# Three edits to the order of work in a two-layer hybrid encoder kernel: when a gate unit's weight chunks are split into halves, and how two sets of small fp32 matmuls are interleaved

## The chip, the cores and the metric

The kernel runs on 1 core of one Trainium2 chip. The metric is the device time of one execution in microseconds (us), the median of several runs. A profile is one execution recorded instruction by instruction; its times count from the start of its span.

## The reference

Two layers (DEPTH = 2) over one sequence of 1024 tokens of width 1024. Per layer, a mixer and then a mixture of experts, each followed by a layer norm of `alpha * x + ...`:

```python
for l in range(DEPTH):
    proj = x @ w_in[l] + b_in[l]
    (fq, fk, fv, ff, rq, rk, rv, rg, hf, hi, hq, hg, mq, gate) = jnp.split(proj, SPLIT_POINTS, axis=-1)
    o_fox = forgetting_attention(_heads(fq), _heads(fk), _heads(fv), ff)
    o_ret = retention(_heads(rq), _heads(rk), _heads(rv), _heads(rg))
    o_hg = hgrn2(_heads(hq), _heads(hi), _heads(hf), _heads(hg), lb_all[l], hgrn_norm_g[l])
    mk, mv = jnp.split(mem @ w_mem_kv[l], 2, axis=-1)
    o_mem = memory_attention(_heads(mq), _heads(mk), _heads(mv))
    branches = jnp.stack([o_fox, o_ret, o_hg, o_mem], axis=2).reshape(B, S, N_BRANCH, BRANCH_W).astype(x.dtype)
    up = jnp.einsum('bsnc,ncd->bsnd', branches, w_branch[l])
    gates = jax.nn.sigmoid(gate.reshape(B, S, N_BRANCH, D))
    mixed = jnp.sum(gates * up, axis=2) @ w_out[l]
    x = _layer_norm(DEEPNORM_ALPHA * x + mixed, ln_g[l, 0], ln_b[l, 0])
    x = _layer_norm(DEEPNORM_ALPHA * x + grouped_moe(x, w_router, b_router, w_e_in[l], w_e_out[l]), ln_g[l, 1], ln_b[l, 1])
```

All branches have 4 heads of 64. In retention and in hgrn2, the output of a chunk is the sum of a term inside the chunk (scores times values) and a term from the carried state (decayed query times state):

```python
o = jnp.einsum('bnhij,bnjhv->bnihv', scores, vc)                                     # retention, inside
o = o + jnp.einsum('bnihd,hi,nbhdv->bnihv', qc, query_decay, states)                 # retention, state
o = jnp.einsum('bhij,bhjv->bhiv', a, vn) + jnp.einsum('bhik,bhkv->bhiv', qn * jnp.exp(b), state)   # hgrn2
```

## The kernel before

Every engine has its own program, and semaphores tie them together; the order of each program is written out by hand. In `at(sem, n)`, n counts within the layer.

Large products are done with both operands split into two fp16 parts, high and low: `product` issues high x high, high x low and low x high, three matmuls of 128x512 (lines L1427 to L1429). Weights come in units. Unit u lies in the slot W[u % 2]. A DMA on SyncE's queue (`load_unit`) brings it as fp32; ScalarE writes the high parts chunk by chunk (`high_parts`, an activation at L607), VectorE the low parts (`low_parts`, a scalar_tensor_tensor at L903, the line of all low parts). The split is done in place: chunk k's fp16 parts are written where raw chunk k - 2 lay, so ScalarE's chunk k waits on `w_lo` for VectorE's chunk k - 2. `unit_loaded(u)` is TensorE's wait for `w_lo` of the unit's last chunk.

The stages of a layer, in order: projections and attention; a retention loop over 8 tiles of 128 tokens, with the projection for HGRN between its parts; the gate stage; the output product and norm; routing; the experts; the final norm.

**The gate stage** has 64 groups g in 16 units (GATE_U = 8 to 23), four groups to a unit. A unit has 5 chunks: 4 of gate weights and 1 of `w_branch`. A group on TensorE (`gate_group`) waits, if g % 4 == 0, for its unit, then for `g_sig` and `g_mul` of two groups earlier; it issues 24 matmuls for the gate logits into PA and 6 for the up product into PB, and counts `g_mm` at their end. ScalarE's `gate_tanh(g)` reads the logits; VectorE's `gate_mul(g)` waits for tanh and for `g_mm` of this group and multiplies (L1108). The four branches follow each other as `place` 0 to 3, 16 groups each: place 0 only writes its product, places 1 and 2 add it with one more instruction (L1111), place 3 adds it (L1113) and then splits the mix into a high part on ScalarE (L730) and a low part on VectorE.

Behind `gate_tanh(g)` stands `next_unit_high(g)`, behind `gate_mul(g)` stands `next_unit_low(g)`: they split chunks of the unit after that of g. Which chunks is what `next_chunks(g)` says. The raw unit must have landed; its DMA was let go when the unit before g's was done.

The HGRN recurrence is laid into the gate stage: a loop over 8 tiles t, with the groups g = 2 + 4t to 5 + 4t between its parts. So the boundary from a group with g % 4 == 3 to the next unit comes between `gate_group(g + 1)` and `gate_group(g + 2)` of the loop, with the four small score products (L1688) in between; groups 34 to 63 follow without HGRN work. After group 63, the output product waits for the mix and for unit OUT_U = 24 (8 chunks), and after its first two 128x512 tiles for unit OUT_U + 1.

**The small products.** In retention, per tile, TensorE does for each head the inner term (L1605: 128x128 weights, 64 columns, into PB with `start=h < 2`), then for each head the state term (L1609: 64 rows, heads alternating between rows 0-63 and 64-127), then the state update (L1614). In HGRN it is the inner term per head (L1696), then for each half c of the tile and each head the state term (L1701: 64 rows and 64 columns). They are fp32 and appear as two instructions each.

Of the kernel before, what the change touches and what calls it, by code (L numbers as in the profile page):

```python
# [24 lines left out]
P = 128  # L25
# [5 lines left out]
H = 4  # L31
# [70 lines left out]
def trunk(nc, x, mem, w_in, b_in, w_mem_kv, hgrn_lb, hgrn_norm_g, w_branch, w_out, ln_g, ln_b,  # L102
          w_router, b_router, w_e_in, w_e_out, consts, chunk_mask, out):
    with ExitStack() as ctx:
# [255 lines left out]
        def gate(g):  # L360
            u, i = GATE_U + g // 4, g % 4
            return u, g // 16, ORDER[g // 16], g // 4 % 4 * 2 + i // 2, i // 2, i % 2

        def next_chunks(g):

            if g // 4 + 1 == GROUPS // 4:
                return (range(0), range(0, 4), range(4, 8), range(0))[g % 4]
            return (range(0), range(0, 3), range(3, 5), range(0))[g % 4]

        def loads(eng, i):  # L370

# [203 lines left out]
        def _(act):  # L575
# [18 lines left out]
            with act.Fori(0, LAYERS) as l:  # L594
                at = lambda s, n: l * per[s.name] + n

                def high_parts(u, chunks=None):

                    slot = u % 2
                    n = w_width(u)  # L600
                    for k in range(5 if GATE_U <= u < OUT_U else 8) if chunks is None else chunks:
                        if k == 0:
                            act.wait_ge(w_ld[slot], at(w_ld[slot], landed_to(u)))
                        if k >= SPARE:

                            act.wait_ge(w_lo, at(w_lo, chunks_to(u) + k - SPARE + 1))
                        nc.scalar.activation(WS[slot][:, k, 0, 0:n], W[slot][:, k + SPARE, 0:n], ACT.Copy, scale=SW  # L607
                                             ).then_inc(w_hi, 1)
# [123 lines left out]

                def next_unit_high(g):

                    if GATE_U + g // 4 + 1 <= OUT_U:
                        high_parts(GATE_U + g // 4 + 1, next_chunks(g))

                gate_tanh(0)
                decays(0)
# [20 lines left out]
                for g in range(PRE + 4 * NT, GROUPS):  # L760
                    if g == PRE + 4 * NT + 1:
                        copy_ot(4 * NT - 1, 2, NT - 1)
                    gate_tanh(g)
                    next_unit_high(g)
                high_parts(OUT_U + 1)


# [105 lines left out]
        def _(v):  # L873
# [37 lines left out]
            with v.Fori(0, LAYERS) as l:  # L911
                at = lambda s, n: l * per[s.name] + n

                def low_parts(u, chunks=None):
                    slot = u % 2
                    n = w_width(u)
                    for k in range(5 if GATE_U <= u < OUT_U else 8) if chunks is None else chunks:
                        v.wait_ge(w_hi, at(w_hi, chunks_to(u) + k + 1))
                        low_part(WS[slot][:, k, 1, 0:n], W[slot][:, k + SPARE, 0:n], SW, WS[slot][:, k, 0, 0:n]
                                 ).then_inc(w_lo, 1)  # L920
# [196 lines left out]
                        v.drain()  # L1117

                def next_unit_low(g):
                    if GATE_U + g // 4 + 1 <= OUT_U:  # L1120
                        low_parts(GATE_U + g // 4 + 1, next_chunks(g))

                gate_mul(0)
                decayed(0)
# [43 lines left out]
                for g in range(PRE + 4 * NT, GROUPS):  # L1168
                    if g == PRE + 4 * NT + 1:
                        low_ot(4 * NT - 1, 2, NT - 1)  # L1170
                    gate_mul(g)
                    next_unit_low(g)
                low_parts(OUT_U + 1)


# [227 lines left out]
        def _(pe):  # L1403
# [18 lines left out]
            with pe.Fori(0, LAYERS) as l:  # L1422
# [162 lines left out]
                for t in range(NT):  # L1585
                    pe.wait_ge(r_rot, at(r_rot, t + 1))
                    for c in range(4):
                        q = nc.tensor.transpose(PC[:, 0, c * P:(c + 1) * P], ROT[:, c * P:(c + 1) * P], ident)
                    q.then_inc(r_tr, 1)
                    project_pair(6, t, 0, 40 + 2 * t)  # L1590
                    if t >= 1:
                        pe.wait_ge(r_on, at(r_on, t))
                        transpose_o(2 * NT + t - 1, ON[:, (t - 1) % 2, :])
                    pe.wait_ge(r_qk, at(r_qk, t + 1))
                    for h in range(H):
                        rows, c = head(0, h)
                        q = mm(PC[:, h % 2, c * P:(c + 1) * P], QKT[rows, (2 + c) * P:(3 + c) * P],
                               QKT[rows, c * P:(c + 1) * P], start=True, stop=True)
                    q.then_inc(r_sc, 1)
                    project_pair(6, t, 1, 41 + 2 * t)  # L1600
                    pe.wait_ge(r_mk, at(r_mk, t + 1))
                    for h in range(H):
                        rows, c = head(0, h)
                        val = RN[:, t, 2 * BW + h * HD:2 * BW + (h + 1) * HD]
                        mm(PB[:, h % 2, c * HD:(c + 1) * HD], STM[:, h * P:(h + 1) * P], val, start=h < 2, stop=False,  # L1605
                           skip_group_check=True)
                    for h in range(H):
                        rows, c = head(0, h)
                        mm(PB[:, h % 2, c * HD:(c + 1) * HD], QDT[rows, c * P:(c + 1) * P], rstate[rows, c, :],  # L1609
                           start=False, stop=True, skip_group_check=True)  # L1610
                    for h in range(H):
                        rows, c = head(0, h)
                        val = RN[:, t, 2 * BW + h * HD:2 * BW + (h + 1) * HD]
                        q = mm(PD[rows, 0, c * HD:(c + 1) * HD], KDC[t % 2][:, h * HD:(h + 1) * HD], val,  # L1614
                               start=True, stop=True)
                    q.then_inc(r_o, 1)
# [40 lines left out]
                for t in range(NT):  # L1657
                    val = HN[:, t, BW:2 * BW]
                    g = PRE + 4 * t
                    pe.wait_ge(h_pr, at(h_pr, t + 1))  # L1660

                    pe.wait_ge(ot_cp, at(ot_cp, 3 * NT + max(t, 1)))
                    for i, src in enumerate((QM, Q2, KM)):
                        for j in range(2):
                            q = nc.tensor.transpose(flat(PC)[:, (2 * i + j) * P:(2 * i + j + 1) * P],
                                                    src[:, j * P:(j + 1) * P], ident)
                    q.then_inc(h_tr, 1)
                    gate_group(g)

                    if t >= 1:  # L1670
                        pe.wait_ge(h_on, at(h_on, t))
                        pe.sem_inc(passed, 1)
                    for c in range(2):
                        rc = slice(c * CH, (c + 1) * CH)
                        for h in range(H):
                            rows, p = head(0, h)
                            q = mm(PD[rows, c, p * HD:(p + 1) * HD], K3[rc, h * HD:(h + 1) * HD],
                                   val[rc, h * HD:(h + 1) * HD], start=True, stop=True)
                    q.then_inc(h_kv, 1)
                    if t + 1 < NT:  # L1680
                        running_sums(t + 1)
                    gate_group(g + 1)
                    pe.wait_ge(h_tc, at(h_tc, t + 1))

                    pe.wait_ge(h_st, at(h_st, t + 1))
                    for h in range(H):
                        rows, p = head(0, h)
                        q = mm(PD[:, h % 2, (p + 1) * P:(p + 2) * P], TKM[rows, p * P:(p + 1) * P],  # L1688
                               TQM[rows, p * P:(p + 1) * P], start=True, stop=True)
                    q.then_inc(h_a, 1)  # L1690
                    gate_group(g + 2)
                    pe.wait_ge(h_am, at(h_am, t + 1))
                    for h in range(H):
                        rows, p = head(0, h)
                        o = PD[:, h % 2, P + p * HD:P + (p + 1) * HD]
                        mm(o, AT[:, h * P:(h + 1) * P], val[:, h * HD:(h + 1) * HD], start=h < 2, stop=False,  # L1696
                           skip_group_check=True)
                    for c in range(2):
                        for h in range(H):
                            rows, p = head(0, h)  # L1700
                            q = mm(PD[c * CH:(c + 1) * CH, h % 2, P + p * HD:P + (p + 1) * HD],  # L1701
                                   TQ2[rows, p * P + c * CH:p * P + (c + 1) * CH], hstate[rows, t % 2, c, p, :],
                                   start=False, stop=c == 1, skip_group_check=True)
                    q.then_inc(h_o, 1)
                    if t >= 1:
                        if t + 1 < NT:
                            pe.wait_ge(h_e, at(h_e, t + 2))
                        transpose_o(3 * NT + t - 1, ON[:, (t - 1) % 2, :], 2)
                    gate_group(g + 3)
# [171 lines left out]
```

## Time and profile before

| | |
|---|---|
| median of 3 runs | 3365.26 us (3365.12 to 3367.06) |
| the profiled execution | 3365.12 us, its span 3363.4 us |
| mean granted clock of TensorE | 0.920 of full |
| PE (matmuls) | 2922.3 us busy, 87% |
| PEld (weight loads, beside PE) | 1584.6 us, 47% |
| DVE (VectorE) | 1580.4 us, 47% |
| ACT (ScalarE) | 1144.5 us, 34% |
| POOL (GpSimd) | 261.8 us, 8% |
| chain that ended last | PE 70%, issue 9%, DVE 5% |

A matmul is pipelined: an fp16 one of 512 columns is recorded as 0.38 us long, and the next one starts 0.215 us after it where the granted clock is 1.00. So starts are to be compared with starts. The granted clock has two levels, 1.00 (2.4 GHz) and 0.50 (1.2 GHz); what lies between is a mean over a stretch.

The timeline merges neighbours of one kind: its columns are start (us), duration of the merged row, engine, line, operation, output<-inputs, active rows*columns (PE), shapes, how many, and in brackets the idle time before it with what ended it.

### The profile page before, as it was taken

Reading aid. Unit: us, or ns where it says so; the run is one execution under the profiler, and the core shown is the slowest. Engines: PE = TensorE matmul, PEld = TensorE weight load, DVE = VectorE, ACT = ScalarE, POOL = GpSimd, SP = SyncE. Lnnn points to the kernel's source line nnn. Section 1 sums busy time; section 2 is a strip of 40 time slices with the busy share of each in tenths; the row PEclk is TensorE's granted clock in tenths of the full one; section 3 lists DMA queues with packets and bytes.
Section 4 is the critical chain, followed back from the end, with each engine's and each line's share of the span. In section 5 each row is a group of like instructions: output and inputs, shape, how many; then the busy total and the mean of one; then the engine's idle time right before and its main releaser. Section 6 shows DMA issues by size and latency. Waiting matters only on the chain.

```text
span 3363.4 us, 46865 instructions
## 1 busy us (share of the span) xinstructions
PE 2922.3 (87%) x15514; PEld 1584.6 (47%) x15515; DVE 1580.4 (47%) x2569; ACT 1144.5 (34%) x1781; POOL 261.8 (8%) x162
## 2 busy tenths in 40 slices
PE   6899899999999379999268998999999992899992
PEld 3456654554444234444134665545544451444441
DVE  3323454344343277656533333643433433577657
ACT  3223403222231066556231234032222300477652
POOL 0000000000003320000400000000000034100005
PEclk8989899999999689999678998999999995999995
DMA  9300101111121288768511001011111214689755
GB/s 365 118 1 1 51 1 48 36 44 48 48 77 68 113 318 341 285 235 312 198 58 63 1 1 51 1 48 48 48 48 48 91 38 163 231 346 366 296 209 169
DMA packets 157045, 422.68 MB, mean 126 GB/s; under 512 B 13956, under 2 KB 59184, under 8 KB 156048
## 3 DMA queue, kind: packets, MB, share of 16 engines
q1 hardware_dynamic: 133408, 328.65, 26.7%
q10 hardware_dynamic: 13552, 55.58, 4.1%
q0 software_dynamic: 9920, 36.29, 3.1%
q8 instruction: 98, 1.61, 0.2%
q14 instruction: 67, 0.55, 0.1%
HBM read 352.31 MB, written 72.35 MB: 126 GB/s over the span
## 4 chain that ended last, share of the span: by engine, by line
PE 70%; issue 9%; DVE 5%; PEld 3%; ACT 3%; DMA 3%; POOL 2%; DVEq 1%; POOLq 1%; SPq 1%; ACTq 0%; PEldq 0%
PE PA L1772 15%; PE PA L1427 10%; PE PA L1428 10%; PE PA L1429 10%; PE PB L1791 8%; PE PC L1408 2%; PE PB L1429 2%; PE PB L1427 2%; PE PB L1428 2%; PE PB L1521 1%; PE PD L1548 1%; POOLq L535 1%; POOL RC L536 1%; PEld PA L1427 1%; PEld PA L1429 1%
## 5 line engine op out<-in xcount | busy, mean ns | idle before, releaser
L1772 PE MATMUL PA<-XT,RA 128*128 128x512 f16 x2304 | 511.5, 382 | 35.8 <-DVE RA L903 32.1
L1427 PE MATMUL PA<-XT,W 128*128 128x512 f16 x1216 | 462.5, 380 | 6.3 <-DVE W L903 5.5
L1428 PE MATMUL PA<-XT,W 128*128 128x512 f16 x1216 | 462.4, 380 | 0.0
L1429 PE MATMUL PA<-XT,W 128*128 128x512 f16 x1216 | 462.2, 380 | 0.0
L1772 PEld LDWEIGHTS PA<-XT,RA 128*128 128x128 f16 x2304 | 226.6, 98 | 303.0 <-issue 41.2
L903 DVE SCALAR_TENSOR_TENSOR XT<-OT,XT 128x1024 f16<-128x1024 f32 x256 | 299.4, 1242 | 105.3 <-ACT XT L794 105.2
L794 ACT ACTIVATE XT<-OT 128x1024 f16<-128x1024 f32 x256 | 247.4, 1043 | 149.0 <-DMA OT<-in_w_e_in_dram 107.2
L903 DVE SCALAR_TENSOR_TENSOR W<-W 128x512 f16<-128x512 f32 (+2 forms) x320 | 199.5, 661 | 174.2 <-ACT W L607 161.3
L1791 PE MATMUL PB<-W,WK 128*128 128x512 f16 x1152 | 260.8, 384 | 8.6 <-DVE W L903 5.8
L726 ACT ACTIVATE WK<-PA,bT 128x512 f32<-128x512 f32 x128 | 88.0, 687 | 494.8 <-PE PA L1429 494.2
L1427 PE MATMUL PA<-W,XT 128*128 128x512 f16 (+1 forms) x640 | 233.8, 365 | 13.6 <-DVE W L903 12.7
L1428 PE MATMUL PA<-W,XT 128*128 128x512 f16 (+1 forms) x640 | 232.9, 364 | 0.0
L1429 PE MATMUL PA<-W,XT 128*128 128x512 f16 (+1 forms) x640 | 232.6, 364 | 0.0
L1108 DVE SCALAR_TENSOR_TENSOR MKV<-WK,PB 128x512 f32<-128x512 f32 x96 | 66.0, 687 | 339.6 <-PE PB L1429 339.6
L607 ACT ACTIVATE W<-W 128x512 f16<-128x512 f32 (+2 forms) x320 | 181.5, 602 | 120.8 <-DVE W L903 64.2
L1427 PEld LDWEIGHTS PA<-XT,W 128*128 128x128 f16 x1216 | 120.6, 99 | 146.2 <-issue 9.6
L1429 PEld LDWEIGHTS PA<-XT,W 128*128 128x128 f16 x1216 | 119.3, 98 | 144.5 <-issue 1.7
L1428 PEld LDWEIGHTS PA<-XT,W 128*128 128x128 f16 x1216 | 119.2, 98 | 135.9 <-issue 1.5
L1791 PEld LDWEIGHTS PB<-W,WK 128*128 128x128 f16 x1152 | 113.8, 99 | 137.4 <-issue 9.0
L903 DVE SCALAR_TENSOR_TENSOR W<-RA,W 128x1024 f16<-128x1024 f32 x128 | 149.8, 1221 | 13.3 <-ACT W L800 12.7
L650 ACT ACTIVATE WK<-WK,nm 128x128 f32<-128x128 f32 (+7 forms) x64 | 49.6, 775 | 303.6 <-DVE nm L981 303.6
L527 POOL TENSOR_TENSOR st<-st,CO 128x4 f32<-128x4 f32 x16 | 16.2, 1011 | 1535.7 <-DVE st L1157 1535.7
(304 smaller groups left out, 4052.0 us busy)
## 6 DMA issues: line engine op xcount, KB each, us to landing
OT<-in_w_e_in_dram SPq DMA_DIRECT2D x256, 512.0 KB, 7.6
RA<-in_w_e_out_dram SPq DMA_DIRECT2D x128, 512.0 KB, 6.4
W<-in_w_in_dram SPq DMA_DIRECT2D x104, 512.0 KB, 4.5
RA<-rows SPq DMA_DIRECT2D x50, 512.0 KB, 5.1
rows<-WK ACTq DMA_DIRECT2D x48, 512.0 KB, 5.7
rows<-RA ACTq DMA_DIRECT2D x1, 16384.0 KB, 58.6
W<-in_w_branch_dram SPq DMA_DIRECT2D x32, 256.0 KB, 4.7
W<-in_w_out_dram SPq DMA_DIRECT2D x16, 512.0 KB, 5.4
```

The source lines that it names most:

```text
L607: nc.scalar.activation(WS[slot][:, k, 0, 0:n], W[slot][:, k + SPARE, 0:n], ACT.Copy, scale=SW).then_inc(w_hi, 1)
L650: nc.scalar.activation(s[:, 0:w], s[:, 0:w], ACT.Exp, bias=nm[:, n % 2, 4:5], accum_out=rs[:, n % 4, 0:1]).then_inc(p_ok, 1)
L726: nc.scalar.activation(TH[g % 2], PA[:, g % 2, :], ACT.Tanh, bias=bT[:, 6 + n * KD + d:7 + n * KD + d], scale=0.5 * UN).then_inc(g_sig, 1)
L794: nc.scalar.activation(EIS[:, 0, k, :], WEI[:, k, :], ACT.Copy, scale=SW).then_inc(ei_hi, 1)
L903: return stt(dst, src, scale, high, ALU.mult, ALU.subtract)
L1108: stt(acc if place == 0 else ups, TH[g % 2], 1.0, up, ALU.add, ALU.mult).then_inc(g_mul, 1)
L1408: q = nc.tensor.transpose(flat(dst)[:, k * P:(k + 1) * P], src[:, k * P:(k + 1) * P], ident)
L1427: mm(dst, lhs(0), rhs(0), start=first, stop=False)
L1428: mm(dst, lhs(0), rhs(1), start=False, stop=False)
L1429: return mm(dst, lhs(1), rhs(0), start=False, stop=last)
L1772: q = mm(PA[:, half, :], ROWS[:, a, k * P:(k + 1) * P], EIS[:, b, k, half * HALF:(half + 1) * HALF], start=k == 0 and a + b == 0, stop=k = ...
L1791: q = mm(PB[:, half, :], HIDS[:, a, k * P:(k + 1) * P], EOS[:, b, k, half * HALF:(half + 1) * HALF], start=k == 0 and a + b == 0, stop=k = ...
```

## The change

1. `next_chunks` is gone. The chunks of the next gate unit were split as (0, 1, 2), (3, 4) behind the groups with g % 4 == 1 and 2; they are now (0, 1), (2, 3), (4) behind g % 4 == 1, 2 and 3.
2. The chunks of unit OUT_U were split as 0-3, 4-7 behind groups 61 and 62; they are now 0-2, 3-5, 6-7 behind groups 61, 62 and 63. ScalarE and VectorE change alike.
3. In retention and in HGRN, each head's inner term is followed at once by its state term(s), where before all inner terms came ahead of all state terms. Every head's inner term now has `start=True`, and retention's leave `skip_group_check` out.

```diff
-        def next_chunks(g):
-
-            if g // 4 + 1 == GROUPS // 4:
-                return (range(0), range(0, 4), range(4, 8), range(0))[g % 4]
-            return (range(0), range(0, 3), range(3, 5), range(0))[g % 4]
-
...
                 def next_unit_high(g):
 
-                    if GATE_U + g // 4 + 1 <= OUT_U:
-                        high_parts(GATE_U + g // 4 + 1, next_chunks(g))
+                    if g % 4 and GATE_U + g // 4 + 1 < OUT_U:
+                        i = 2 * (g % 4 - 1)
+                        high_parts(GATE_U + g // 4 + 1, range(i, min(i + 2, 5)))
...
                     gate_tanh(g)
                     next_unit_high(g)
+                    if g >= GROUPS - 3:
+                        i = 3 * (g - GROUPS + 3)
+                        high_parts(OUT_U, range(i, min(i + 3, 8)))
                 high_parts(OUT_U + 1)
...
                 def next_unit_low(g):
-                    if GATE_U + g // 4 + 1 <= OUT_U:
-                        low_parts(GATE_U + g // 4 + 1, next_chunks(g))
+                    if g % 4 and GATE_U + g // 4 + 1 < OUT_U:
+                        i = 2 * (g % 4 - 1)
+                        low_parts(GATE_U + g // 4 + 1, range(i, min(i + 2, 5)))
...
                     gate_mul(g)
                     next_unit_low(g)
+                    if g >= GROUPS - 3:
+                        i = 3 * (g - GROUPS + 3)
+                        low_parts(OUT_U, range(i, min(i + 3, 8)))
                 low_parts(OUT_U + 1)
...
                         val = RN[:, t, 2 * BW + h * HD:2 * BW + (h + 1) * HD]
-                        mm(PB[:, h % 2, c * HD:(c + 1) * HD], STM[:, h * P:(h + 1) * P], val, start=h < 2, stop=False,
-                           skip_group_check=True)
-                    for h in range(H):
-                        rows, c = head(0, h)
+                        mm(PB[:, h % 2, c * HD:(c + 1) * HD], STM[:, h * P:(h + 1) * P], val, start=True, stop=False)
                         mm(PB[:, h % 2, c * HD:(c + 1) * HD], QDT[rows, c * P:(c + 1) * P], rstate[rows, c, :],
-                           start=False, stop=True, skip_group_check=True)
+                           start=False, stop=True)
...
                         o = PD[:, h % 2, P + p * HD:P + (p + 1) * HD]
-                        mm(o, AT[:, h * P:(h + 1) * P], val[:, h * HD:(h + 1) * HD], start=h < 2, stop=False,
+                        mm(o, AT[:, h * P:(h + 1) * P], val[:, h * HD:(h + 1) * HD], start=True, stop=False,
                            skip_group_check=True)
-                    for c in range(2):
-                        for h in range(H):
-                            rows, p = head(0, h)
+                        for c in range(2):
                             q = mm(PD[c * CH:(c + 1) * CH, h % 2, P + p * HD:P + (p + 1) * HD],
                                    TQ2[rows, p * P + c * CH:p * P + (c + 1) * CH], hstate[rows, t % 2, c, p, :],
                                    start=False, stop=c == 1, skip_group_check=True)
```

## Rows read from the trace of the kernel before

**Rows 1.** Windows, TensorE: stretch, its length, busy (instructions), granted clock, DMA share, GB/s.
```profile
428.00:535.00 107.00, 106.64 (x665) 1.00 0.05 14
553.00:1002.80 449.80, 449.80 (x2418) 1.00 0.15 46
```

**Rows 2.** Timeline, TensorE, a unit boundary inside the HGRN loop.
```profile
576.43 0.38 PE L1429 MATMUL PB<-OT,W 128*128 128x512 f16 x1
...
577.39 0.39 PE L1427 MATMUL PA<-XT,W 128*128 128x512 f16 x1
```

**Rows 3.** Timeline, VectorE: groups of place 0 and of place 2.
```profile
560.99 0.69 DVE L1108 SCALAR_TENSOR_TENSOR RA<-WK,PB 128x512 f32<-128x512 f32 x1 [3.88 <-PE PB L1429]
561.84 2.08 DVE L903 SCALAR_TENSOR_TENSOR W<-W 128x512 f16<-128x512 f32 x3 [0.16 <-issue]
...
576.92 0.69 DVE L1108 SCALAR_TENSOR_TENSOR RA<-WK,PB 128x512 f32<-128x512 f32 x1 [3.94 <-PE PB L1429]
...
886.37 0.69 DVE L1108 SCALAR_TENSOR_TENSOR MKV<-WK,PB 128x512 f32<-128x512 f32 x1 [5.00 <-PE PB L1429]
...
887.76 2.07 DVE L903 SCALAR_TENSOR_TENSOR W<-W 128x512 f16<-128x512 f32 x3
```

**Rows 4.** Timeline, VectorE, a group of place 3.
```profile
996.45 0.69 DVE L1108 SCALAR_TENSOR_TENSOR MKV<-WK,PB 128x512 f32<-128x512 f32 x1 [0.77 <-PE PB L1429]
...
999.47 2.68 DVE L903 SCALAR_TENSOR_TENSOR W<-W 128x512 f16<-128x512 f32 x4 [0.16 <-issue]
```

**Rows 5.** Timeline, TensorE and VectorE, from group 63 into the output product.
```profile
1002.44 0.38 PE L1429 MATMUL PB<-OT,W 128*128 128x512 f16 x1
1006.01 0.39 PE L1427 MATMUL PA<-W,RA 128*128 128x512 f16 x1 [3.19 <-DVE RA L903]
...
1017.16 0.39 PE L1427 MATMUL PA<-W,RA 128*128 128x512 f16 x1 [0.61 <-DVE W L903]
...
1005.09 0.69 DVE L903 SCALAR_TENSOR_TENSOR RA<-MKV,RA 128x512 f16<-128x512 f32 x1 [0.69 <-ACT RA L730]
1011.64 5.46 DVE L903 SCALAR_TENSOR_TENSOR W<-W 128x512 f16<-128x512 f32 x8 [5.86 <-ACT W L607]
```

**Rows 6.** Timeline, TensorE, small products; a narrow window cuts a merged row.
```profile
436.53 1.00 PE L1605 MATMUL PB<-RA,WK 128*128 128x64 f32 x8
...
437.25 0.28 PE L1605 MATMUL PB<-RA,WK 128*128 128x64 f32 x1
437.46 0.44 PE L1609 MATMUL PB<-rstate,WK 64*128 64x64 f32 x4
...
437.62 0.50 PE L1609 MATMUL PB<-rstate,WK 64*128 64x64 f32 x6
438.05 0.28 PE L1614 MATMUL PD<-RA,WK 128*64 128x64 f32 x2
...
437.84 0.28 PE L1609 MATMUL PB<-rstate,WK 64*128 64x64 f32 x2
...
583.87 1.00 PE L1696 MATMUL PD<-RC,WK 128*128 128x64 f32 x8
584.80 0.47 PE L1701 MATMUL PD<-hstate,WK 64*64 64x64 f32 x16
...
584.91 0.37 PE L1701 MATMUL PD<-hstate,WK 64*64 64x64 f32 x12
...
585.06 0.22 PE L1701 MATMUL PD<-hstate,WK 64*64 64x64 f32 x1
585.21 0.39 PE L1427 MATMUL PA<-XT,W 128*128 128x512 f16 x1
```

**Rows 7.** Windows and, last, timeline of TensorE: the clock behind two pauses.
```profile
1006.00:1014.00 8.00, 7.99 (x37) 1.00 1.04 387
1213.70:1219.50 5.80, 5.80 (x14) 0.50 1.03 386
...
1213.69 8.62 PE L1772 MATMUL PA<-XT,RA 128*128 128x512 f16 x26 [3.67 <-DVE XT L903]
```

## The prediction

> **What bounds the kernel now.** I read the page's shares first: TensorE is the only engine near full. Which stages it fills is in the windows, and there the change lies: in the retention loop and in the gate stage TensorE has matmul work in all but 0.4 us of the whole stretch, at granted clock 1.00 [rows 1]. So in these two stages nothing that ScalarE, VectorE or a DMA does earlier can bring the end forward, and everything that makes TensorE pause, or spreads its own instructions, comes out at the end in full. Next I read the timelines at the places the diff touches: a unit boundary of the gate stage (TensorE [rows 2], VectorE [rows 3, 4]), the end of the stage [rows 5], and the small fp32 products that are reordered [rows 6]. Last, how the clock took pauses of several lengths [rows 5, 7]. Both layers run the same code, so all is counted for one layer and doubled.
>
> **The last weight chunk of a unit.** Before, VectorE writes chunks 0 to 2 of the next unit behind `gate_mul` of the group with g % 4 == 1 and chunks 3, 4 behind that with g % 4 == 2, a whole group ahead of the boundary. After, the split is 0-1, 2-3 and 4, and chunk 4 comes behind `gate_mul(g)` with g % 4 == 3. That instruction waits on `g_mm`, the end of this very group on TensorE, and the next thing TensorE wants is `unit_loaded(u)`, which waits for chunk 4. So at each of the 15 boundaries of a layer TensorE now waits for: VectorE's evictions of the group, one low part, and the wake-up. Queued behind TensorE's wait is all of the next group; nobody else suffers before that.
>
> Let s be the start of a group's last matmul. VectorE's stt starts at s + 0.49 (576.43 to 576.92) [rows 2, 3]. From the stt to a low part that follows it: 0.85 us where the group only writes its product (place 0; 560.99 to 561.84), 1.39 where a tensor_tensor adds it (places 1, 2; 886.37 to 887.76) [rows 3], 3.02 where the mix is also split between ScalarE and VectorE (place 3; 996.45 to 999.47) [rows 4]. One low part is 0.69 (2.08 for 3) [rows 3]. Wake-up: 0.06 us (1017.10 to 1017.16) or, with two more wait instructions behind the one that ends last, 0.23 (1005.78 to 1006.01) [rows 5]; here one more follows, so I take 0.15 and keep both ends. ScalarE's high part of chunk 4 is no term: its tanh needs only the first 24 of 30 matmuls, it no longer stops for `w_lo`, and in place 3 it comes just behind the high mix part, as it did ahead of the low part at 999.47.
>
> Without the wait TensorE starts the next group at s + 0.96 inside the HGRN loop, where four small products (L1688) lie between (576.43 to 577.39) [rows 2], and at s + 0.22 outside it. The pauses added:
> - place 0, 4 boundaries (after groups 3, 7, 11, 15): 0.49 + 0.85 + 0.69 + 0.15 - 0.96 = 1.22
> - place 1, 4 (19 to 31): 0.49 + 1.39 + 0.69 + 0.15 - 0.96 = 1.76
> - place 2, 4 (35 to 47), no small products in between: 2.72 - 0.22 = 2.50
> - place 3, 3 (51, 55, 59): 0.49 + 3.02 + 0.69 + 0.15 - 0.22 = 4.13
>
> The unit OUT_U is split 0-2, 3-5, 6-7 over groups 61 to 63, so two low parts (1.34, from 2.68 for 4 [rows 4]) stand behind the last mix part. TensorE restarts after group 63 at 1002.44 + 0.49 + 3.02 + 1.34 + 0.15 = 1007.44 and not at 1006.01, 1.43 later. But it stops again before the third output tile for unit OUT_U + 1, whose chunks hang on a DMA and are low at 1017.10 whatever happens [rows 5]; 48 matmuls at 0.216 from 1007.44 end at 1017.8, so 0.64 remains.
> Sum: 4 x 1.22 + 4 x 1.76 + 4 x 2.50 + 3 x 4.13 + 0.64 = 34.95 a layer, **+69.9 us** (67 to 72 with the ends of the wake-up).
>
> What the smoother split gives: ScalarE no longer stands idle for `w_lo` between chunks 1 and 2, and VectorE's bursts shrink from three chunks to two. TensorE had no idle time in the stage [rows 1], so it is worth 0; a gain is bounded by the 0.0 us it idles there.
>
> **The reordered small products.** Counts don't change: 8 full (128x128) instructions and then 8 or 16 tiled ones, 16 times in all (8 per layer) in each loop. The order does: retention went full x8, tiled x8, and goes full x2, tiled x2 four times; HGRN goes full x2, 64x64 x4 four times. Each change of shape is a longer step from one start to the next than a step within a shape [rows 6]: full to tiled 0.21 (437.25 to 437.46), 64x128 to another shape 0.21 (437.84 to 438.05), 64x64 to full 0.15 (585.06 to 585.21), and the first step within a shape after a change 0.16 (437.46 to 437.62) or, for 64x64 tiles that load half the columns, 0.11 (584.80 to 584.91). The first full pair follows f16 work without a change; its step I take at 0.06, about half of a usual 0.10 (436.53 to 437.25 in 7 steps), as its weights are loaded ahead.
> - Retention: 0.06 + 3 x 0.16 (full pairs) + 4 x 0.21 + 4 x 0.16 (tiled pairs) + 4 x 0.21 = 2.86, against 1.52 now (436.53 to 438.05): +1.34. The tiled pair of one head no longer has the other head's row half beside it.
> - HGRN: 0.06 + 0.48 + 0.84 + 4 x 0.11 + 4 x 0.15 = 2.42, against 1.34 (583.87 to 585.21): +1.08. I let the two column halves of one head run beside each other.
> Times 16: 21.4 + 17.3 = **+38.7 us**. Bounds: if those halves don't overlap, 3 steps of 0.11 for 1, 4 x 0.12 more each, +8; if a change cost no more than any other step, retention would be 16 x 0.11 = 1.8, its pairs no longer side by side, and HGRN what it is, together +5. I take the measured steps, since every change in the trace shows them.
> The Trainium skill speaks against this edit (TensorEngine Tiling (Array Packing), Key Properties): a change of tiling mode, not of tile, drains the engine. The trace agrees, 0.21 against 0.10 [rows 6]; by the rule each pass pays for 8 changes where it had 2, which is the +38.7, and without it the +5. The same section lets different tiles work in parallel, by which the HGRN halves overlap; the other case would be the +8.
>
> **The clock.** A pause of 3.19 us at the end of the gate stage left the clock at 1.00 [rows 5, 7]. One of 3.67 was followed by 5.8 us at the half level (0.50), in which 14 matmuls ran and not 27: 2.7 us lost [rows 7]. After, each place-3 boundary is a pause of 4.13 + 0.22 - 0.38 = 3.97, and the end of the stage is one of 3.19 + 1.43 = 4.62. I take all 8 as costing 2.7 each, **+21.6 us**; below, 0; above, the 8 place-2 pauses of 2.34 too, +21.6 more. That a pause shorter than the unharmed 3.19 does harm is unlikely.
>
> **Sum.** 69.9 + 38.7 + 21.6 = +130.2 on the profiled execution's 3365.1 us (span 3363.4), 0.1 under the median of the runs: 3495.
>
> **Rivals.**
> - The clock holds through 4 us pauses: nothing between 3.19 and 3.67 is seen in the trace, and only one pause of 3.67. +108.6: 3474. Chance 0.17.
> - The clock falls at shorter pauses as well: +152: 3517. Against it, the 3.19 row. 0.07.
> - The changes of shape are nearly free, because the four heads' accumulations are handed on in a better order: 69.9 + 5 + 21.6: 3462. Against it, every step in [rows 6]. 0.08.
> - A wait takes more: with retention's r_on or HGRN's h_on chain late besides. Both have a whole projection or group (over 5 us) between, so at most the sum above with +8: 3503, counted with the forecast.
> - The other side: not slower. Chunk 4 would have to be low before TensorE wants it, from s + 0.22 (or 0.96) on, when VectorE can't have begun the eviction ahead of it (s + 0.49). Only if TensorE had waited on VectorE in the stage before would the shorter bursts pay, and the reordered products would have to run as a finer mix of full and tiled work, hiding the tiled 0.59 and 0.41 us of each pass behind the full ones: 16 x 1.0 = -16, 3349. It decides if a change of shape costs nothing and nothing waits at a boundary. 0.02.
> - That the edit changes nothing (chunk 4 hidden anyway, orders equally long): 0.01.
>
> **Numbers.** The forecast with its bounds (3484 to 3508) has 0.65. Predicted 3495. The range 3455 to 3515 takes in the clock that holds and the cheap changes of shape, and leaves out the widest clock case and the faster one. A change of 0.2% (7 us) is about what can be told from none here: slower 0.97, same 0.01, faster 0.02.
>
> **What would show it.** In the page after, the gate stage's PE line gets waits of L1427 on DVE W L903, 15 a layer, of 1.2 to 4.1 us, where now there are none; the retention loop grows by 10.7 us a layer with no new wait; PEclk shows dips behind groups 51, 55, 59 and 63. I am wrong if those waits are absent or there are fewer than 30, if a pass of the small products keeps its 1.5 and 1.3 us, or if time shows up in the expert stage, which I leave alone.

## The result and the profile after

The changed kernel took 3505.16 us (median of 4 runs, 3500.70 to 3505.61) beside 3366.16 for the kernel before (4 runs, 3365.12 to 3367.57): ratio 1.041, 95% interval 1.0392 to 1.0428. That is +139.0 us; the prediction said +130 and 3495. The profiled execution took 3507.59 us.

Where the time went is read from the same four stretches of layer 0 in both kernels: the retention loop, the gate stage up to group 33, the gate stage from group 34, and the output product. First the windows of the changed kernel (columns as in [rows 1]):
```profile
439.40:553.70 114.30, 113.87 (x628) 0.96 0.06 18
571.00:846.60 275.60, 264.38 (x1517) 1.00 0.12 39
846.60:1072.50 225.90, 204.81 (x904) 0.95 0.14 45
1072.50:1097.10 24.60, 20.12 (x82) 0.86 0.46 172
```
The same windows of the kernel before, between the same instructions:
```profile
436.50:535.50 99.00, 98.54 (x627) 1.00 0.05 16
551.80:808.00 256.20, 255.49 (x1517) 1.00 0.13 42
808.00:1002.50 194.50, 194.50 (x904) 1.00 0.16 52
1002.50:1023.90 21.40, 17.59 (x82) 1.00 0.54 197
```
The counts of matmuls agree (within one), so it is the same work in more time: +15.3, +19.4, +31.4 and +3.2 us, 69.3 in layer 0, 138.6 if layer 1 does the same. The two profiled executions differ by 142.5 us. Laid side by side matmul by matmul, the four stretches cost 70.3 us in layer 0 and 70.1 in layer 1; 2.9 us had arisen ahead of the first retention loop, where nothing was changed, and everything else, the experts included, gives back 0.8. In the second and third stretch TensorE is now idle for 11.2 and 21.1 us where it had 0.7 and 0.0. In the first it is idle for 0.4 us, as before, but its clock is below 1.00.

The boundaries. Timeline of TensorE in the changed kernel, after groups 3 (place 0), 19 (place 1), 35 (place 2), 51 (place 3) and 63:
```profile
594.70 0.38 PE L1431 MATMUL PB<-OT,W 128*128 128x512 f16 x1
...
596.87 0.39 PE L1429 MATMUL PA<-XT,W 128*128 128x512 f16 x1 [1.14 <-DVE W L901]
...
730.92 0.39 PE L1429 MATMUL PA<-XT,W 128*128 128x512 f16 x1 [1.66 <-DVE W L901]
...
862.36 0.39 PE L1429 MATMUL PA<-XT,W 128*128 128x512 f16 x1 [2.31 <-DVE W L901]
...
980.90 0.60 PE L1429 MATMUL PA<-XT,W 128*128 128x512 f16 x1 [3.95 <-DVE W L901]
...
1077.33 0.61 PE L1429 MATMUL PA<-W,RA 128*128 128x512 f16 x1 [4.48 <-DVE W L901]
```
Each names the low part of the weights (L901 in this kernel) as what ended the idle time. From the last matmul of group 3 to the next group it is 2.17 us, where [rows 2] show 0.96. The list of TensorE's waits in layer 0's gate stage has one row, 15 times, once for each boundary:
```profile
PE PA L1429 <- DVE W L901: 32.3, 15, 4.0
```
VectorE at a place-3 boundary, beside [rows 4]: eviction, sum, low mix part, and behind them chunk 4, alone and last:
```profile
977.05 0.69 DVE L1106 SCALAR_TENSOR_TENSOR MKV<-WK,PB 128x512 f32<-128x512 f32 x1 [1.81 <-PE PB L1431]
977.83 0.69 DVE L1111 TENSOR_TENSOR MKV<-RA,MKV 128x512 f32<-128x512 f32 x1
979.22 0.69 DVE L901 SCALAR_TENSOR_TENSOR RA<-MKV,RA 128x512 f16<-128x512 f32 x1 [0.70 <-ACT RA L724]
980.08 0.69 DVE L901 SCALAR_TENSOR_TENSOR W<-W 128x512 f16<-128x512 f32 x1 [0.16 <-issue]
```
It ends at 980.77 and TensorE starts at 980.90.

The small products, beside [rows 6]: one pass of retention (L1607 full, L1608 tiled, up to the state update L1613) and one of HGRN (L1695 full, L1698 tiled):
```profile
439.45 0.33 PE L1607 MATMUL PB<-RA,WK 128*128 128x64 f32 x2
439.72 0.43 PE L1608 MATMUL PB<-rstate,WK 64*128 64x64 f32 x2
440.08 0.43 PE L1607 MATMUL PB<-RA,WK 128*128 128x64 f32 x2
440.44 0.43 PE L1608 MATMUL PB<-rstate,WK 64*128 64x64 f32 x2
...
442.26 0.45 PE L1613 MATMUL PD<-RA,WK 128*64 128x64 f32 x8
...
603.35 0.33 PE L1695 MATMUL PD<-RC,WK 128*128 128x64 f32 x2
603.61 0.33 PE L1698 MATMUL PD<-hstate,WK 64*64 64x64 f32 x4
603.87 0.43 PE L1695 MATMUL PD<-RC,WK 128*128 128x64 f32 x2
...
605.75 0.39 PE L1429 MATMUL PA<-XT,W 128*128 128x512 f16 x1
```
439.45 to 442.26 is 2.81 us where it was 1.52; 603.35 to 605.75 is 2.40 where it was 1.34. No row of either pass names a wait: nobody keeps the engine, its own changes of shape take the time.

The clock, by windows of TensorE in the changed kernel: 3 us behind each of the four place-2 pauses, then behind the three place-3 pauses and the one of group 63, and last two stretches inside the retention loop, where no pause is near:
```profile
862.50:865.50 3.00, 3.00 (x15) 1.00 1.04 355
891.80:894.80 3.00, 3.00 (x9) 0.50 0.70 234
921.00:924.00 3.00, 3.00 (x15) 1.00 1.02 348
949.80:952.80 3.00, 3.00 (x9) 0.50 0.84 287
981.00:984.00 3.00, 3.00 (x8) 0.54 0.44 143
1012.50:1015.50 3.00, 3.00 (x8) 0.50 0.43 139
1045.30:1048.30 3.00, 3.00 (x8) 0.50 0.99 367
1077.50:1080.50 3.00, 3.00 (x8) 0.50 1.01 384
...
458.20:461.50 3.30, 3.30 (x9) 0.50 0.00 0
519.60:522.90 3.30, 3.30 (x11) 0.50 0.00 0
```
All four long pauses are followed by the half level (1.2 GHz), as are two of the four of 2.31 us, and the retention loop falls to it without any.

### The profile page after: what moved, and what is told of

It is laid out like the page before. It is cut to its first block, busy times and chain, and to the rows that moved or that the text cites. A ratio compares the mean times of both kernels' runs of the same rounds, so it can differ in the third digit from the quotient of the medians.

```text
span 3505.9 us, 46865 instructions
## 1 busy us (share of the span) xinstructions
PE 3003.2 (86%) x15514; PEld 1622.2 (46%) x15515; DVE 1577.7 (45%) x2569; ACT 1142.4 (33%) x1781; POOL 260.9 (7%) x162
## 4 chain that ended last, share of the span: by engine, by line
PE 71%; issue 9%; DVE 7%; DMA 3%; PEld 2%; ACT 2%; POOL 2%; DVEq 1%; POOLq 1%; SPq 1%; PEldq 0%; ACTq 0%
PE PA L1769 14%; PE PA L1429 10%; PE PA L1430 10%; PE PA L1431 10%; PE PB L1788 7%; PE PC L1410 2%; PE PB L1431 2%; PE PB L1429 2%; PE PB L1430 2%; PE PB L1523 1%; DVE W L901 1%; DMA W<-in_w_in_dram 1%; PE PD L1550 1%; POOLq L529 1%; POOL RC L530 1%
## 5 line engine op out<-in xcount | busy, mean ns | idle before, releaser
L1429 PE MATMUL PA<-XT,W 128*128 128x512 f16 x1216 | 471.0, 387 | 70.9 <-DVE W L901 70.2
L1431 PE MATMUL PA<-XT,W 128*128 128x512 f16 x1216 | 470.3, 387 | 0.0
L1430 PE MATMUL PA<-XT,W 128*128 128x512 f16 x1216 | 470.1, 387 | 0.0
L901 DVE SCALAR_TENSOR_TENSOR XT<-OT,XT 128x1024 f16<-128x1024 f32 x256 | 300.4, 1244 | 105.5 <-ACT XT L792 105.4
L901 DVE SCALAR_TENSOR_TENSOR W<-W 128x512 f16<-128x512 f32 (+2 forms) x320 | 199.4, 660 | 174.0 <-ACT W L601 162.0
L1429 PE MATMUL PA<-W,XT 128*128 128x512 f16 (+1 forms) x640 | 238.0, 372 | 14.0 <-DVE W L901 13.1
L1430 PE MATMUL PA<-W,XT 128*128 128x512 f16 (+1 forms) x640 | 237.2, 371 | 0.0
L1431 PE MATMUL PA<-W,XT 128*128 128x512 f16 (+1 forms) x640 | 236.1, 369 | 0.0
L901 DVE SCALAR_TENSOR_TENSOR W<-RA,W 128x1024 f16<-128x1024 f32 x128 | 149.0, 1218 | 11.6 <-ACT W L798 11.4
```

Of the source, the lines that this page charges most:

```text
L901: return stt(dst, src, scale, high, ALU.mult, ALU.subtract)
L1429: mm(dst, lhs(0), rhs(0), start=first, stop=False)
L1430: mm(dst, lhs(0), rhs(1), start=False, stop=False)
L1431: return mm(dst, lhs(1), rhs(0), start=False, stop=last)
```

## The experiments

All are compared with the kernel before, run on the same chips; the times of before were 3365.4 to 3365.7 us in them. The theory: the cost has two independent causes, TensorE asking at a boundary for a chunk that VectorE can't yet have made, and changes of the array's shape; the clock adds to both. The rivals: the smaller bursts are themselves what counts, the reorder costs nothing, or the clock dips come from somewhere else.

| run | us (range) | ratio, 95% interval | change |
|---|---|---|---|
| split_only | 3455.45 (3452.74 to 3457.77) | 1.0269 (1.0252 to 1.0286) | +90.0 |
| order_only | 3412.64 (3409.21 to 3414.10) | 1.0142 (1.0125 to 1.0159) | +47.2 |
| order_retention | 3396.97 (3393.95 to 3401.36) | 1.0095 (1.0078 to 1.0112) | +31.5 |
| chunk4_early | 3365.58 (3362.27 to 3367.88) | 0.9999 (0.9990 to 1.0009) | +0.2 |
| order_pairs | 3375.28 (3372.47 to 3376.16) | 1.0026 (1.0015 to 1.0037) | +9.6 |
| late_place2 | 3395.20 (3393.03 to 3398.10) | 1.0090 (1.0073 to 1.0107) | +29.5 |
| late_place3 | 3402.69 (3400.59 to 3402.86) | 1.0110 (1.0093 to 1.0127) | +37.0 |
| late_out | 3367.60 (3366.36 to 3369.97) | 1.0007 (0.9997 to 1.0016) | +1.9 |
| split_chunk_waits | 3367.45 (3365.07 to 3369.78) | 1.0006 (0.9997 to 1.0016) | +1.7 |
| before_chunk_waits | 3347.45 (3345.80 to 3350.47) | 0.9944 (0.9931 to 0.9958) | -18.3 |

**split_only**, the change without its third part:
```diff
-                        mm(..., STM[:, h * P:(h + 1) * P], val, start=True, stop=False)
+                        mm(..., STM[:, h * P:(h + 1) * P], val, start=h < 2, stop=False, skip_group_check=True)
+                    for h in range(H):
+                        rows, c = head(0, h)
                         mm(..., QDT[rows, c * P:(c + 1) * P], rstate[rows, c, :], ...)
```
(and HGRN's alike).

> The change with both orders of the small products put back, so that only the late chunks remain. My sum: the pauses of the prediction, 69.9 us, and a clock cost between 0 and 22 us: +70 to +92 over the kernel before, 3436 to 3458, and the retention loop as long as before (98.7 us from its first small product to its last) with the clock at 1.00 in it. Rival (the order is most of the cost, the late chunk is mostly hidden by the small products of the loop): under +50.

+90.0, within. The retention loop is what it was and the gate stage has all of the loss. Its windows, TensorE:
```profile
435.20:534.10 98.90, 98.53 (x627) 1.00 0.05 15
550.20:1044.60 494.40, 461.35 (x2420) 0.98 0.13 42
```

**order_only**, the third part alone, on the kernel before.

> The kernel before with both orders of the small products changed and the chunks split as before. My sum of steps: +38.7 us; what the retention loop adds beyond it (it grew by 15.3 us and not 10.7 in layer 0 of the changed kernel) would come from short spells of the half clock, so +38.7 to +50: 3405 to 3416. Rival (a change of shape costs nearly nothing, the growth there came from another state of the run): +5 or less.

+47.2: the two parts add up, 90.0 + 47.2 = 137.2 of 139.0, within the intervals.

**order_retention**, of that only retention's.

> The kernel before with only retention's order changed. By steps 16 x 1.34 = +21.4 us; if the spells of the half clock in the retention loop come from this order, 5 us a layer more: +31, 3397, and the windows of the retention loop show a granted clock under 1.00. Rival (the spells come from somewhere else, for instance the pauses of the gate stage in the layer ahead): +21, and the clock at 1.00 in the loop of layer 0, which has no gate stage ahead of it.

+31.5, which leaves 15.7 for HGRN's order. That is a difference of two medians with intervals of some 6 us each way; the traces are sharper. From the start of the gate stage to the first output matmul the kernel before takes 453.46 us (552.55 to 1006.01) and order_only 461.99 (565.31 to 1027.30): 8.5 more, just the 8 x 1.06 of the steps. The retention loop, which in layer 0 has no gate stage ahead of it, has the low clock here too, and the gate stage behind it has none:
```profile
438.70:553.00 114.30, 113.89 (x628) 0.95 0.06 18
570.00:1020.00 450.00, 450.00 (x2420) 1.00 0.15 46
```
The dips belong to retention's new order. 16 x 1.28 = 20.5 us are steps, and the other 11 come with the half clock, nearly all of them in the loop, which is 15.3 us longer in each layer for 10.2 of steps. How many dips the same code gets isn't fixed: layer 0's loop has three here and one in order_only, where it grows by 12.4 us only.

**chunk4_early**: the first burst is two chunks, as in the change, but chunk 4 stays a group ahead:
```diff
-            return (range(0), range(0, 3), range(3, 5), range(0))[g % 4]
+            return (range(0), range(0, 2), range(2, 5), range(0))[g % 4]
```

> The kernel before with the gate chunks split as 0-1 and 2-3-4, so the smoother first half of the split but chunk 4 still one group ahead of the boundary. If the group behind which chunk 4 stands is the cause, no pause appears and the time is that of the kernel before, 3366 within 3 us, with no wait of TensorE on a low part at a boundary. Rival (the smaller first burst is itself what counts, for better or worse): over 0.2% away from 3366, a gain if ScalarE's shorter waits reach TensorE.

No difference, and no wait on a low part in the gate stage. The size of the bursts makes no difference that these runs can tell; the group behind which the last chunk stands does.

**order_pairs**, half of the third part (calls shortened):
```diff
+                    for h0 in (0, 2):
+                        for h in (h0, h0 + 1):
                             mm(inner term of h, start=True)
+                        for h in (h0, h0 + 1):
                             mm(state term of h)
```

> The kernel before with both orders changed half way: two heads' inner terms, then these two heads' state terms, twice. If each change of shape costs its measured step and two heads' tiles again run side by side, retention's pass goes from 1.52 to 1.82 us and HGRN's from 1.34 to 1.60, +9 us in all: 3374, to 3384 if the retention loop still falls to the half clock. Rival (the cost is the loss of the side-by-side row halves and not the changes of shape): retention 1.5, HGRN 1.3, no cost.

+9.6. Retention's pass is 439.19 to 440.99, 1.80 us, and HGRN's 1.62; the loop has no clock dip:
```profile
439.19 0.55 PE L1606 MATMUL PB<-RA,WK 128*128 128x64 f32 x4
439.67 0.44 PE L1610 MATMUL PB<-rstate,WK 64*128 64x64 f32 x4
440.04 0.66 PE L1606 MATMUL PB<-RA,WK 128*128 128x64 f32 x4
440.62 0.44 PE L1610 MATMUL PB<-rstate,WK 64*128 64x64 f32 x4
440.99 0.39 PE L1615 MATMUL PD<-RA,WK 128*64 128x64 f32 x6
```
And its retention loop as a window:
```profile
439.10:540.40 101.30, 100.90 (x628) 1.00 0.06 16
```
The rival falls: two heads' tiles run side by side again, and the two added changes of shape still cost 0.28 us a pass. The lost neighbour, the other head's tiled product that ran beside in the other row half, is a small part of the rest. In the changed kernel one head's tiled pair takes 0.36 us to the next full product (439.72 to 440.08), 0.21 of it the change; the four steps of 0.15 that remain stand beside 0.38 us for all steps within the tiled products before [rows 6], so 0.2 of retention's 1.29. `start=True` for every head, which came with the new order, stands in order_pairs as well, so it is worth no more than that run's 0.28.

**late_place2** and **late_place3**, chunk 4 late for a part of the groups only; **late_out**, only unit OUT_U split over 61 to 63:
```diff
+            if 32 <= g < 48:      # late_place3: 48 <= g < 60
+                return (range(0), range(0, 2), range(2, 4), range(4, 5))[g % 4]
...
-                return (range(0), range(0, 4), range(4, 8), range(0))[g % 4]
+                return (range(0), range(0, 3), range(3, 6), range(6, 8))[g % 4]
```

> The kernel before with chunk 4 late only in groups 32 to 47: 8 pauses of 2.31 us where TensorE went on before, 2.47 us of delay each. Delay alone: +19.8 us, 3385. In the changed kernel 3 of these 8 pauses were followed by 3.4 us at the half clock, 1.7 us each: +25, 3390. Rival (the pauses of place 3 alone bring the half clock): +20 exactly, granted clock 1.00 in the whole gate stage.

+29.5 (the changed kernel's profile has 4 such dips behind its 8 pauses, not the 3 this expectation says). The pauses are the expected ones; the other 9.7 us, more than was expected, are with the clock: 5 of the 8 pauses have a dip behind them, two in layer 0 and three in layer 1. TensorE in windows from a 2.31 us pause on:
```profile
878.60:881.00 2.40, 0.09 (x2) 1.00 0.40 91
881.20:884.60 3.40, 3.40 (x10) 0.53 0.90 303
884.80:888.20 3.40, 3.40 (x17) 1.00 0.00 0
```
10 matmuls in 3.4 us at the half level and 17 in the next 3.4. The rival, that only the pauses of place 3 bring the half level, is out.

> The kernel before with chunk 4 late only in groups 48 to 59: 6 pauses of 3.95 us, 4.11 us of delay each. Delay alone: +24.7, 3390. With the half clock behind each for 3.4 or 6.8 us: 1.7 to 2.9 us each, +35 to +42, 3400 to 3407.

+37.0: 24.7 of delay and 12.3 with the clock. The old pause of 3.19 us at the end of the stage, from 1022.1 on in this kernel, is followed by a dip here, in both layers:
```profile
1025.60:1028.60 3.00, 3.00 (x8) 0.50 1.04 389
```

> The kernel before with unit OUT_U split 0-2, 3-5, 6-7 and all else as before. The restart after group 63 is 1.3 us later, of which 0.6 us a layer is left behind the wait for unit OUT_U + 1, and the pause becomes 4.48 us and is followed by the half clock for up to 6.8 us, 2.7 us lost: +6.6, 3372. Rival (the clock holds, as it does behind the 3.19 us pause): +1.2, not to be told from 3365.

+1.9, from no change not to be told (interval 0.9997 to 1.0016). The pause was 4.48 us as expected. The time alone can't decide for the rival, and the trace decides against it: the half level follows the pause in both layers, but for half of the 6.8 us that the term had at most, so the term was too high.
```profile
1008.40:1011.60 3.20, 3.20 (x9) 0.50 1.05 407
1011.80:1015.00 3.20, 3.20 (x16) 1.00 1.02 380
```

**split_chunk_waits**: the late split stays, but TensorE asks for a chunk where it reads it. This is split_only and:
```diff
+                def chunk_loaded(u, k):
+                    pe.wait_ge(w_lo, at(w_lo, chunks_to(u) + k + 1))
...
-                    if g % 4 == 0:
-                        unit_loaded(u)
                     pe.wait_ge(g_sig, at(g_sig, g + 1))
                     for k in range(KD):
+                        if g % 4 == 0 and k % 2 == 0:
+                            chunk_loaded(u, k // 2)
...
                     pe.wait_ge(g_mul, at(g_mul, g + 1))
+                    if g % 4 == 0:
+                        chunk_loaded(u, 4)
```
and the same for the two output units, at each k of their first tile.

> The late split of the changed kernel with both orders put back (as in the run of the split alone, +90 us), but TensorE asks for each chunk only where it first reads it: chunks 0 to 3 in the logits product, chunk 4 ahead of the up product, 24 matmuls (5.2 us) into the group, and likewise chunk by chunk for units OUT_U and OUT_U + 1. If the cost is only that TensorE asks for chunk 4 before VectorE can have made it, all pauses at the boundaries go, and the half clock with them: 3365, or 1 to 2 us less from the wait for OUT_U + 1. Rival (VectorE or ScalarE falls behind with the late chunk and other waits take the place): over +10.

+1.7 instead of +90. VectorE makes chunk 4 just as late, and TensorE wants it 24 matmuls later. The retention loop and the gate stage:
```profile
438.00:537.00 99.00, 98.22 (x625) 1.00 0.06 17
549.50:1005.30 455.80, 452.01 (x2420) 1.00 0.14 46
```
The idle time of the second row is one wait at the start of the stage, for ScalarE. TensorE no longer waits for the whole unit ahead of its first group (2.77 us in the kernel before), gets to this point sooner and stands there 3.79 us where it stood 0.71; a dip follows:
```profile
PE PC L1655 <- ACT BR L706: 3.8, 1, 3.8
555.20:558.40 3.20, 3.20 (x12) 0.50 0.00 0
```
The expectation had all of the half clock gone; this one is new and makes the gate stage 1.7 us longer than before in each layer. Even so the loss was never VectorE's work, nor its order as such, but the pair of late work and an early question.

**before_chunk_waits**: the same in the kernel before, and for every projection's first use of a unit:
```diff
-                def project(j, n, lhs, rhs):
+                def project(j, n, lhs, rhs, new=None):
                     bank_free(j)
                     for k in range(KD):
+                        if new is not None:
+                            chunk_loaded(new, k)
```

> The kernel before with every weight unit waited for chunk by chunk at its first use. In the gate stage nothing changes. Ahead of units 0 and 1 TensorE idles 6 to 18 us, the last 4 to 5 of them for the low parts of chunks 1 to 7, one each 0.7 us; it could begin behind chunk 0 and keep up. Up to 4.4 us for each of 4 such waits and 0.6 for OUT_U + 1, twice: -10 to -19 us, 3347 to 3356. Rival (the spared idle time only means more matmuls at the half clock, which follows such an idle stretch anyway): under 5 us gained.

-18.3, within, and faster than both kernels; the rival is out. That nothing changes in the gate stage was wrong: it is 1.7 us longer a layer, as in split_chunk_waits. The first product of layer 0 starts at 41.23 behind 13.22 us of idle time:
```profile
41.23 0.40 PE L1427 MATMUL PA<-RA,W 128*128 128x256 f16 x1 [13.22 <-DVE W L903]
```
In the kernel before it is 45.92 and 17.88:
```profile
45.92 0.39 PE L1427 MATMUL PA<-RA,W 128*128 128x256 f16 x1 [17.88 <-DVE W L903]
```
By the start of the retention loop the lead has grown to 10 us (the loop's windows run from 426 in this kernel and from 436.5 before).

## Why the prediction was right, and where it was off

The waits at the boundaries and the cost of the changes of shape were right, in mechanism and in size. The clock was not: it holds the whole gap of 9 us (130 for 139).

*The last chunk.* Forecast delays 1.22, 1.76, 2.50 and 4.13 us. Measured: 2.17 - 0.96 = 1.21 at place 0; at place 1 the pause is 0.52 longer, 1.73; at places 2 and 3 the pauses of 2.31 and 3.95, less the 0.22 step and with the last matmul's 0.38, give 2.47 and 4.11. They add up to 34.0 a layer of the 34.3 forecast, without OUT_U. It came out so close because every piece of the path existed before, in another place: the step from eviction to low part for each place, the length of a low part, the wake-up between two measured ends. Where chunk 4 was moved past `gate_mul`, what counted was that `gate_mul` waits for the very group whose end TensorE reaches next.

*OUT_U.* The restart was 1.29 us later than before, forecast 1.43; two low parts took 1.29 us and the wake-up 0.06, for 1.34 and 0.15.

*No gain from smoother bursts.* chunk4_early shows it: 0.9999.

*The small products.* Forecast passes of 2.86 and 2.42 us, measured 2.81 and 2.40; 16 x (1.29 + 1.06) = 37.6 us for 38.7. The passes grow with the number of changes, 1.52, 1.80 and 2.81 us for 2, 4 and 8 of them in retention, and order_pairs shows that it is not the lost neighbour alone. The trace agrees with the Trainium skill's rule (TensorEngine Tiling (Array Packing), Key Properties) that a change of mode drains the engine. The column halves of one HGRN head do run beside each other (603.61 to 603.87 for four), so the +8 bound wasn't drawn (by its own terms, two more steps of 0.11 for each of four heads in 16 passes, it would have been 14).

*The clock* is the term that missed: 21.6 us forecast, all behind the 8 long pauses, and about 33 found. In the changed kernel's own stretches, less delays and steps, 5.0 us a layer remain in the retention loop, 9.2 in the third stretch (31.4 less 4 x 2.47 and 3 x 4.11) and about 2.6 in the fourth. A dip behind a pause of 2.31 costs 1.7 us (890.74 to 920.81, 30.07 us, beside 28.38 from 862.36 to 890.74, which has none). So about 17 us belong to the 8 long pauses, about 7 to pauses of 2.31 and 10 to the retention loop. The first was put too high and the other two at nothing, and that the errors partly cancel is luck. Three things in it were wrong.
- "I take all 8 as costing 2.7 each": behind the long pauses the half level was always there, as said, but late_place3 has 12.3 us for 6 of them, 2.1 each, and late_out 1.9 for its two with their delay.
- "That a pause shorter than the unharmed 3.19 does harm is unlikely": it does. Behind 2.31 us, two of four pauses in layer 0 were followed by the half level, and late_place2 has 9.7 us for 8. The pause of 3.19 without harm [rows 5, 7] was taken for a bound; it stands unchanged in nine of the profiled kernels, once in each layer, and in 12 of these 18 cases a dip follows it. The row that the bound rested on was one of the other six.
- Retention's reorder was priced by its steps alone. Its loop falls to the half level without any pause: 15.3 us a layer, of which 8 x 1.29 = 10.3 are steps and 5.0 go with the clock. TensorE's record shows it busy in 113.87 of 114.30 us there, so the sign to look at was not idle time. order_retention puts it on this edit; order_pairs, with 4 changes a pass and not 8, has no dip.

Summed from the separate runs: 68 (pauses) + 37.6 (steps) + 10 (clock in retention) + 22 (clock from late_place2 and late_place3) + 2 (late_out) = 140 for the 139.0. HGRN's order, with nearly the same step cost, brings no dip: its stage grew by its steps alone. Why was not tried; there each pass lies in four gate groups, in retention in two projections.

## What to carry to other kernels

A producer's work that is moved by one place is paid for only where the consumer asks for it: look up what the instruction ahead of the moved one waits for, and what the consumer does next. Where a unit is waited for as a whole, waiting piece by piece at the first read took 88 us off the late split and 18 off the kernel as it was, though TensorE then runs into its next wait sooner. And on TensorE keep small products of one array shape together: each change costs its step whether or not anything waits.

## What the runs showed of the hardware

- A change of the array's shape costs from start to start 0.20 to 0.21 us from or to 64x128 tiles and 0.15 from 64x64 to full, and the first step behind it 0.16, where a step within full fp32 products of 64 columns is 0.10 to 0.11.
- The granted clock went to the half level behind pauses of 2.31 us in some cases and not in others (4 of 8 in the changed kernel, 5 of 8 in late_place2), and in a loop with no pause but many changes of shape. A dip cost between 1.5 us (10 matmuls where 17 ran next) and 2.8 (14 where 27 fit [rows 7]).
- The 3.19 us pause at the end of the gate stage had no dip behind it in the kernel before [rows 7] and in chunk4_early, in either layer, and had one in 12 of 18 cases over nine kernels, though it lasts 3.19 or 3.20 us in all of them. So a row in which the clock held is no bound. In none of the runs was a pause of 3.95 us or longer inside the gate stage without a dip behind it.
